# Low-part products moved to the end of every weight granule in a split-precision hybrid encoder

### What is the reference?

```python
for l in range(DEPTH):                                   # DEPTH = 2
    h = _rmsnorm(x, norm_g[l])
    z = h @ w_in[l]                                      # 2048 x 5984
    (rq, rk, rv, rg, gq, gk, gv, gg, ga_f, ga_b, pv, pg, mq, mkv, mkr, mg) = jnp.split(z, points, axis=-1)
    y_a = _retention_branch(rq, rk, rv, rg, ...)
    y_b = _gla_branch(gq, gk, gv, gg, ga_f, ga_b, ...)
    y_c = _pool_branch(pv, pg, ...)
    y_d = _mla_branch(mq, mkv, mkr, mg, ..., mla_wq_b[l], ..., mla_wkv_b[l], ...)
    x = x + jnp.concatenate([y_a, y_b, y_c, y_d], axis=-1) @ w_out[l]
```

### What was edited?

The products are put in another order and the waits are placed anew; their number, shapes and operands stay. In a granule of the input projection all products with `hi` come first (high by high, then low x by high weights), and the products with `lo` last; the granule begins on `rounded`, and `split` is waited for ahead of the `lo` products. In the output projection the 8 `hi` products of a granule's four tiles come first, then the 8 with `lo`. The last two granules of a layer still wait for both parts, and within each of their tiles the `lo` products come after the `hi` ones.

```diff
-                def out_tile(j, c, t, slots):
+                def out_tile(j, c, t, slots, parts):
                     r = j % RING
                     into = pair[t // 2][t % 2] if c % 2 == 0 else bank[t]
-                    for i, slot in enumerate(slots):
-                        at = slice(i * 512 + t * P, i * 512 + (t + 1) * P)
-                        if whole(c, t):
-                            for part in range(2):
-                                nc.tensor.matmul(into[:, 0:SEQ], hi[r][:, at], yT[:, slot, part, :],
-                                                 start=slot == 0 and part == 0, stop=False)
-                        else:
-                            nc.tensor.matmul(into[:], hi[r][:, at], yT[:, slot].rearrange("p a t -> p (a t)"),
-                                             start=slot == 0, stop=False)
-                        mm = nc.tensor.matmul(into[:, 0:SEQ], lo[r][:, at], yT[:, slot, 0, :],
-                                              start=False, stop=slot == KT - 1)
-                    if slots[-1] == KT - 1 and t < 3:
-                        mm.then_inc(tile_out.sem, 1)
-                    if t == 3:
-                        mm.then_inc(multiplied[r].sem, 1)
+                    for part in parts:
+                        for i, slot in enumerate(slots):
+                            at = slice(i * 512 + t * P, i * 512 + (t + 1) * P)
+                            if part is lo:
+                                mm = nc.tensor.matmul(into[:, 0:SEQ], lo[r][:, at], yT[:, slot, 0, :],
+                                                      start=False, stop=slot == KT - 1)
+                            elif whole(c, t):
+                                for half in range(2):
+                                    nc.tensor.matmul(into[:, 0:SEQ], hi[r][:, at], yT[:, slot, half, :],
+                                                     start=slot == 0 and half == 0, stop=False)
+                            else:
+                                nc.tensor.matmul(into[:], hi[r][:, at], yT[:, slot].rearrange("p a t -> p (a t)"),
+                                                 start=slot == 0, stop=False)
+                    if lo in parts:
+                        if slots[-1] == KT - 1 and t < 3:
+                            mm.then_inc(tile_out.sem, 1)
+                        if t == 3:
+                            mm.then_inc(multiplied[r].sem, 1)
 
                 def out_granule(j, c, slots, first):
-                    pe.wait_ge(*split[j % RING].at(l, j // RING + 1))
+                    pe.wait_ge(*rounded[j % RING].at(l, j // RING + 1))
...
-                        out_tile(j, c, t, slots)
+                        out_tile(j, c, t, slots, (hi,))
+                    pe.wait_ge(*split[j % RING].at(l, j // RING + 1))
+                    for t in range(4):
+                        out_tile(j, c, t, slots, (lo,))
...
                         for i in (j, j + 1):
-                            out_tile(i, c, t, PLAN[i][1])
+                            out_tile(i, c, t, PLAN[i][1], (hi, lo))
...
                         each = [(i, m) for i in range(per) for m in range(MT)]
+
+                        pe.wait_ge(*rounded[r].at(l, j // RING + 1))
                         if name == "mq":
-
-                            pe.wait_ge(*rounded[r].at(l, j // RING + 1))
                             pe.wait_ge(*xT_rounded.at(l, slots[-1] + 1))
-                            for i, m in each:
-                                product(i, m, t_hi, hi)
+                        for i, m in each:
+                            product(i, m, t_hi, hi)
+                        if name == "mq":
                             pe.wait_ge(*xT_ready.at(l, slots[-1] + 1))
+                        for i, m in each:
+                            product(i, m, t_lo, hi)
                         pe.wait_ge(*split[r].at(l, j // RING + 1))
                         ends = slots[-1] == base + n_slots - 1
                         for i, m in each:
-                            if name != "mq":
-                                product(i, m, t_hi, hi)
-                            product(i, m, t_hi, lo)
-                            mm = product(i, m, t_lo, hi, last=ends and i == per - 1)
+                            mm = product(i, m, t_hi, lo, last=ends and i == per - 1)
                         mm.then_inc(multiplied[r].sem, 1)
```

### What does the profiler show before the change?

The page is one execution under the profiler, slowest core; times in us unless marked ns, Lnnn a source line. Parts: engine busy times, 40 slices in busy tenths (PEclk is TensorE's granted clock), DMA queues, the critical chain, the costliest instruction groups (busy, mean ns, idle before and its releaser), DMA issues.

```text
span 814.2 us, 10644 instructions
## 1 busy us (share of the span) xinstructions
PE 806.4 (99%) x4228; PEld 688.1 (85%) x4228; DVE 501.2 (62%) x691; ACT 412.6 (51%) x571; POOL 31.7 (4%) x36
## 2 busy tenths in 40 slices
PE   9999999999999999999999999999999999999998
PEld 7988888888887888888889888888888878888887
DVE  6763597667467555655685537866765564665553
ACT  8475765554435344433575667554643542553331
POOL 0011000000000010000000200000000000100000
PEclk9999999999999999999999999999999999999999
DMA  9775664546435544566556756645464355445553
GB/s 335 260 275 205 207 207 155 169 142 202 161 130 164 182 134 151 187 192 205 183 177 217 253 184 208 200 135 182 155 199 137 129 196 167 155 156 184 180 178 130
DMA packets 41984, 149.95 MB, mean 184 GB/s; under 512 B 4800, under 2 KB 5312, under 8 KB 41808
## 3 DMA queue, kind: packets, MB, share of 16 engines
q1 hardware_dynamic: 41328, 146.82, 54.4%
q10 hardware_dynamic: 432, 1.22, 0.4%
q0 software_dynamic: 176, 1.25, 0.4%
HBM read 147.17 MB, written 2.10 MB: 183 GB/s over the span
## 4 chain that ended last, share of the span: by engine, by line
PE 92%; ACT 3%; DVE 3%; issue 1%; ACTq 0%; DVEq 0%
PE pair L430 61%; PE pair L375 7%; PE bank L375 6%; PE bank L377 4%; PE pair L377 4%; PE bank L457 3%; DVE lo L1004 1%; PE bank L372 1%; PE bank L701 1%; PE bank L573 1%; PE bank L691 1%; ACT hi L748 1%; PE bank L358 1%; ACT work L766 1%; PE bank L620 1%
## 5 line engine op out<-in xcount | busy, mean ns | idle before, releaser
L1004 DVE TENSOR_TENSOR lo<-raw,hi 128x1024 fp32r<-128x1024 f32 (+3 forms) x272 | 317.6, 1179 | 189.0 <-ACT hi L748 187.4
L748 ACT ACTIVATE hi<-raw 128x1024 fp32r<-128x1024 f32 (+3 forms) x272 | 274.2, 1023 | 227.6 <-PE pair L430 109.7
L430 PE MATMUL pair<-hi,xT_hi 128*128 128x512 f32 (+1 forms) x768 | 292.4, 391 | 3.3 <-DVE lo L1004 3.2
L430 PE MATMUL pair<-hi,xT_lo 128*128 128x512 f32 (+1 forms) x768 | 295.1, 384 | 0.0
L430 PE MATMUL pair<-lo,xT_hi 128*128 128x512 f32 (+1 forms) x768 | 295.0, 384 | 0.0
L430 PEld LDWEIGHTS pair<-hi,xT_hi 128*128 128x128 f32 x768 | 144.1, 188 | 33.8 <-DVE lo L1004 6.0
L430 PEld LDWEIGHTS pair<-hi,xT_lo 128*128 128x128 f32 x768 | 144.1, 188 | 28.1
L430 PEld LDWEIGHTS pair<-lo,xT_hi 128*128 128x128 f32 x768 | 144.4, 188 | 26.3 <-issue 0.4
L375 PE MATMUL pair<-yT,hi 128*128 128x512 f32 x256 | 90.9, 399 | 0.3
L375 PE MATMUL bank<-yT,hi 128*128 128x512 f32 x224 | 79.9, 399 | 0.0
L377 PE MATMUL bank<-yT,lo 128*128 128x256 f32 x256 | 72.0, 281 | 0.0
(11 more groups left out here) (146 smaller groups left out, 542.4 us busy)
## 6 DMA issues: line engine op xcount, KB each, us to landing
raw<-stream SPq DMA_DIRECT2D x272, 512.0 KB, 4.1
xT<-x_in SPq DMA_DIRECT2D x8, 256.0 KB, 6.5
out<-xT SPq DMA_DIRECT2D x3, 512.0 KB, 5.9
consts<-consts_in POOLq DMA_DIRECT2D x1, 1152.0 KB, 8.4
mats<-mats_in ACTq DMA_DIRECT2D x2, 576.0 KB, 5.3
out<-xT SPq DMA_DIRECT2D x4, 128.0 KB, 1.8
consts<-consts_in POOLq DMA_DIRECT2D x1, 64.0 KB, 4.0
gains_all<-gains_in ACTq DMA_DIRECT2D x1, 40.0 KB, 3.1
```

The lines of the kernel that those rows point to most:

```text
L430: return nc.tensor.matmul(pair[a][m][:, 0:width], x_part[:, slots[i], m * P:(m + 1) * P], w_part[r][:, i * 512:i * 512 + width], start=(sl ...
L748: nc.scalar.activation(cut[0], cut[1], ACT.Copy).then_inc(rounded[r].sem, 1)
L1004: nc.vector.tensor_tensor(cut[0], cut[1], cut[2].bitcast(F32), ALU.subtract).then_inc(split[r].sem, 1)
```

### How fast was the old version?

| | |
|---|---|
| median of 3 runs | 813.95 us |
| profiled execution | 816.08 us, span 814.2 us |
| TensorE matmul (PE) | 806.4 us busy (99%), granted clock 1.00 |
| TensorE weight load (PEld) | 688.1 us (85%) |
| VectorE (DVE) | 501.2 us (62%) |
| ScalarE (ACT) | 412.6 us (51%) |
| GpSimd (POOL) | 31.7 us (4%) |
| HBM | 183 GB/s over the span |
| chain that ended last | PE 92%, ACT 3%, DVE 3%, issue 1% |

### Faster or slower?

The edit hardly moved the run time (-0.49%).

The changed kernel takes 809.92 us, the median of 5 runs (809.81 to 809.96), against 813.95 us (813.64 to 814.10) before: a ratio of 0.9951, 95% interval 0.9937 to 0.9966. That is 4.03 us less.

A forecast was written before the change was run, and what follows sets the result against it. The prediction took TensorE, busy for 99% of the span at full clock, to set the time. Its sum was 813.95 - 3.2 - 1.0 + 0.2 = 809.95, say 809.9 us, range 807.2 to 812.9.

The forecast's parts named there:

- all waits for the low part would vanish: TensorE's four recorded waits ending with VectorE's low part, 3.2 us in all, were all taken to go.
- the eight products put first would last until the low part is there: In a granule, eight products of 0.23 us take 1.84 us, about one and a half subtractions of 1.18 us.
- What the waits cost: TensorE's waits for the low part: 3.2 us of recorded gaps, plus 1 us for exposed weight loads and unrecorded gaps.
- 1.0 us for what the records hide: On TensorE, open weight loads after gaps and gaps shorter than the modelled matmul tail: 1 us together, an estimate.
- 0.1 us for each start after a gap: On TensorE, a matmul starting after a gap has its weight load in the open, 0.1 us each.
- the order itself costs nothing and gives nothing: Output projection: 512- and 256-column products start 0.23 and 0.12 us apart alternating; 256-column runs also 0.12, so no cost.
- 0.2 us aside for waits coming back: TensorE, running ahead of VectorE, may wait for transposed or gated tiles; 0.2 us taken off the gain.
- The way to the other side: Grouped order costs TensorE rate, for instance 3 ns at 3,504 granule products, 10.5 us, giving 820 us; slower by over 0.2%: 0.05.

### Why was the prediction right, and where its terms were not?

**The main cause, shown.** TensorE is the bound, and before the change it stood still at four granules a layer until VectorE had the low part, though the high part was there. This was tested in a later session, on one chip, where the kernel before takes 816.5 us and not 813.95, and the changed kernel 809.91 us. Giving the new order and the new waits to these four granules alone, in an otherwise untouched kernel, took the time there from 816.5 to 811.14 us, 5.36 us. The new order with the old waits took 815.54 us. So the greater part is the earlier start, and the grouping of the products adds 0.9 us, all of it in the output projection.

**That all waits for the low part would vanish** was right: 3.2 us in four recorded waits before, none after. That the eight products put first would last until the low part is there was right too: at the granule that lost most, they fill 253.29 to 255.10 us while VectorE, held up by the gates until 253.40, subtracts.

**What the waits cost was undersized.** The prediction took 3.2 us of recorded idle and 1.0 us for what the records hide, 4.2 in all. Between the starts the loss was 5.3 us in two layers, in eight waits and not four. A wait of 1.32 us between two starts, where 0.23 is the rule, and 0.34 us before the next product cost 1.20 us and was recorded as 0.93; two more waits a layer, of some 0.2 us each, were not recorded as idle at all, since the modelled tail of the matmul before, 0.39 us long at starts 0.23 us apart, covers them. The prediction's 0.1 us for each start after a gap was the right size (0.11 us), but it came eight times. The Trainium skill says in "Perfetto Trace Analysis", section "Tensor Engine Instruction (MATMUL, LD_WEIGHTS)", that the start of a matmul is taken when it begins to fetch and that its end is an estimate. The hidden waits here agree with that: the distance of starts shows what the records' ends hide.

**That the order itself costs nothing and gives nothing** was wrong in two terms, of which the second takes back half of the first. In the output projection a granule takes 2.79 us instead of 2.82, because the high product that used to stand between low ones took 0.236 us to the next start, and takes 0.231 now among its own kind, while a low one takes 0.119 instead of 0.117. Over the granules behind the first that is 0.93 us a layer (from start to start 87.55 us instead of 88.48). Why the alternation is slower was not tried. Against it stands a wait that grew: the first granule reaches the third tile after four products instead of eight, 0.5 us sooner, and its accumulator is still being read out by ScalarE. This wait was there before the change too, 0.30 us a layer under the tail of the matmul before it; it became 0.78 us, and the granule takes 3.68 us instead of 3.22. With that granule done tile by tile it took 3.23 us again and the kernel 808.98 us, 0.93 us less than the changed kernel. What is left of both terms is 0.94 us in two layers, and with the output projection as before the change the kernel took 810.85 us, 0.94 us more than the changed one. The prediction had set 0.2 us aside for waits coming back, but for tiles of the mixers made by VectorE, where none came back.

**That the time came out to 0.02 us** was luck, and no proof of the sum. In the first session, where the change was timed, the gain is 4.03 us; in the session of the experiments it is 6.6 us, and there a sum of 4.0 would have been too small by 2.6. If the output projection gives its 0.9 us in the first session too, 3.1 us are left there for the waits, against 5.4 to 5.6 measured in the second: the prediction's 4.2 us would then be 1.1 too many, and where it set down a loss of 0.2 us for the new order, 0.9 us were gained. The two misses would cancel. The changed kernel takes 809.9 us in both sessions, so what differs stands only in the kernel before, perhaps in how long these waits are. That was not shown: no trace exists of the kernel before at 813.95 us, and whether it is the chip that differs isn't known either. Its trace came from an execution of 816.08 us, 2.1 us over the median, and this difference was in the table before and went unread.

**The way to the other side,** a loss of rate by the grouped order, did not come: in the input stages the products of 512 columns start 0.227 us apart on average, before and after.

### What carries over to other kernels?

When an operand comes in two parts made one after the other by two engines, put the products that need only the first part first, and wait for the second in the middle. In the input stages here the new order itself gained nothing measurable, and the earlier start hid a late producer. Look at what else the regrouping brings forward: here an accumulator was asked for before its reader had done with it, and doing one granule a layer tile by tile was worth 0.93 us. Price waits of TensorE by the distances between starts, not by recorded idle time, and compare the profiled execution's time with the median before anything is read off its trace.

### What did the runs show that was not expected?

- The kernel before takes 813.95 us in one session and 816.5 us in another, its executions within 0.5 us of that in each but for the slow one of 1145.55 us; the changed kernel takes 809.9 us in both. The kernel that waits on VectorE at a few points was the one that differed; the cause stays open.
- A product of 512 columns between products of 256 took 0.236 us to the next start, in a run of its own kind 0.231 us; the low product changed from 0.117 to 0.119 us. The granule gained 0.03 us.
- The first product after a wait is followed by its successor only after 0.34 us instead of 0.23, also where no idle was recorded. In the stream of the kernel before a product's weight load starts 0.22 us ahead of it. After the longest wait the load (PEld) and its product both start at 255.90, the next load at 256.01 and the next product at 256.24:

```profile
254.36 0.19 PEld L430 LDWEIGHTS pair<-hi,xT_lo 128*128 128x128 f32 x1
254.58 0.39 PE L430 MATMUL pair<-hi,xT_lo 128*128 128x512 f32 x1
...
255.90 0.19 PEld L430 LDWEIGHTS pair<-hi,xT_hi 128*128 128x128 f32 x1 [1.36 <-DVE lo L1004]
255.90 0.50 PE L430 MATMUL pair<-hi,xT_hi 128*128 128x512 f32 x1 [0.93 <-DVE lo L1004]
256.01 0.19 PEld L430 LDWEIGHTS pair<-lo,xT_hi 128*128 128x128 f32 x1
256.24 0.39 PE L430 MATMUL pair<-lo,xT_hi 128*128 128x512 f32 x1
```

The lead is lost at the wait, 0.11 us each time. The Trainium skill's "TensorE: Matmul & The Clock Gate", section "Step-by-step: what each phase is for", has the engine pull the next weight load ahead of the running matmul. The 0.22 us of lead in the stream agree with that.
